# A store moved ahead of the first weight slot in one DMA queue, and a line copy moved behind the squares

## The chip, the cores and the metric

The kernel runs on one core of a Trainium2 chip. The metric is the device time of one execution in microseconds (us). Lower is better.

## The reference

The program chains two transformer blocks on one sequence of 256 tokens with model width 1024. The parts that the change touches lie at the very start:

```
h = rmsnorm(x, norm_mixer0); x = x + pool_mixer(h, pool_w) * pool_scale     # windows 2, 4, 8, 16
x = x + swiglu(rmsnorm(x, norm_ffn0), w_gate_up[0], w_down[0])               # D_FF = 2816
# then: attention with a relative position bias (16 heads), a second swiglu,
# and the second block, which starts from
mod = silu(c) @ ada_w + ada_b                                                # the "modulation", 6 x 1024
# sparse attention with its own position bias (8 heads), an RWKV branch, 64 experts, final norm
```

Both attentions add a bias that depends only on the distance of two positions, so one line of 512 values for each of the 24 heads is enough. The kernel computes these 24 lines once, at the start.

## The kernel before

**The ring.** All large weights pass through a ring of 11 slots in SBUF, 1536 KB each. `load(n)` (L512) starts the transfer of weight slot n (`ws`), and `load_ada(a)` (L516) that of modulation piece a (`ada`). Both are issued on SyncE's queue (SP), in the order in which they are written. The first loads are: the selector, `rel`, `vec`, `x`, `inv_count`, ada 0 and 1, `pool_w` (L520), ada 2 and 3, and `load(0)`. Then SP waits for `line_copied`, and issues the constants (L526), the store of the bias lines (L527), and `load(1)` to `load(6)`. The later loads each wait for a slot to become free.

**The bias lines.** TensorE (PE) multiplies `relw` by the selector into PSUM bank 7 (L799) and raises `pe_step`. ScalarE (ACT) copies the 24x512 result into `line_sb` in SBUF (L1426) and raises `line_copied`. SP then stores it to DRAM as `bias_line`, each of the 24 lines 32 times (24 x 32 rows of 2 KB, 1536 KB in all), and the end of that store raises `line_stored`. `line_sb` lies in scratch columns that the feed-forward stage uses again, so VectorE (DVE) waits for `line_stored` in `first_start`.

**ACT at the start.** It waits for `vec`, computes the sigmoid of `c` (L1423), loads the table of the square root (through a one-column activation, L1350), copies the lines (L1426), squares `x` in four parts for the norm (`norm_squares(0)`, L1366), and takes the root (L1369) when PE has summed the squares (`norm_sum(0)`, L693). After the pool mixer it runs `ffn_start` (L1376): it waits for weight slot 0 and rounds its gate and up parts to `gu_hi`. Then follow `norm_squares(1)` (L1364 to L1366), where parts 0 and 1 wait for the first two residuals of the pool mixer and parts 2 and 3 for the other two.

**PE at the start.** It runs the line product, `norm_sum(0)`, then (behind waits for the gated `c` and for `line_copied`) six of eight chunks of modulation group 0 (L792), the pool mixer (L811), the last two chunks, `norm_sum(1)`, four clearing products (L699) and the feed-forward stage (L715 to L717). That stage runs over 22 steps; each needs one weight slot, its rounded part `gu_hi` by ACT and the remainder `slot_lo` by DVE (L1759).

**DVE before the feed-forward stage** is written out by hand in `first_start`:

```
pool_residual(0)
pool_residual(1)
split()                      # waits for gu_hi of slot 0, L1759
dve.wait_ge(line_stored, 16)
h_lo_pair(0)                 # L1768
pool_residual(2)             # L1885
h_lo_pair(1)
pool_residual(3)
h_lo_pair(2)
h_lo_pair(3)
add_modulation(0)            # waits for the constants, L1843
```

Of the kernel before, what the change touches and what calls it, by code (L numbers as in the profile page):

```python
# [12 lines left out]
ACT = mybir.ActivationFunctionType  # L13
# [5 lines left out]
T = 256  # L19
# [5 lines left out]
HEADS_1, HEADS_2, HEAD = 16, 8, 64  # L25
# [12 lines left out]
SHIFTS = 32  # L38
# [110 lines left out]
def build(nc, xT, vec, consts, selector, inv_count, pool_w, ws, ada, rel, lora, router, router_bias, experts, final_row, out):  # L149
    bias_line = nc.dram_tensor("bias_line", (HEADS_1 + HEADS_2, SHIFTS, 2 * T), F32, kind="Internal").ap()  # L150
# [3 lines left out]
    with ExitStack() as ctx:  # L154
        def sb(name, shape, dt=F32):
            return ctx.enter_context(nc.sbuf_tensor(name, shape, dt))

        def sem(name):
            return ctx.enter_context(nc.semaphore(name))
# [12 lines left out]
        small = sb("small", [P, 72])  # L172
# [5 lines left out]
        B = [banks[:, i, :] for i in range(8)]  # L178

        def view(lo, *dims, base=scr):  # L180
            n = int(np.prod(dims))
            v = base[:, lo:lo + n]
            if len(dims) == 2:
                return v.rearrange("p (a b) -> p a b", a=dims[0])
            if len(dims) == 3:
                return v.rearrange("p (a b c) -> p a b c", a=dims[0], b=dims[1])
            return v
# [5 lines left out]
        def slot(n):  # L193
            return ring[:, PLACE[n] * SLOT:(PLACE[n] + 1) * SLOT]

        def vcol(name, c):
            return vecs[:, VEC[name][0] + c:VEC[name][0] + c + 1]
# [6 lines left out]
        eps, gn_eps, eps_squared = small[:, 0:1], small[:, 1:2], small[:, 36:37]  # L204
# [40 lines left out]
        line_sb, sel_sb = view(13952, 2 * T), view(0, 2 * T)  # L245
# [109 lines left out]
        ones_ready, pe_step, line_copied, line_stored, bias_loaded = (sem(s) for s in ("ones_ready", "pe_step", "line_copied", "line_stored", "bias_loaded"))  # L355
# [148 lines left out]
        def _(sp):  # L504
# [6 lines left out]
            def load(n):  # L511
                sp.dma_start(slot(n), ws[n]).then_inc(landed[PLACE[n]], 16)  # L512

            def load_ada(a):
                p = ADA_PLACE[a]
                sp.dma_start(ring[:, p * SLOT:(p + 1) * SLOT], ada[a]).then_inc(landed[p], 16)  # L516
# [3 lines left out]
            sp.dma_start(poolw, pool_w).then_inc(pool_loaded, 16)  # L520
            load_ada(2)
            load_ada(3)
            load(0)
            sp.wait_ge(line_copied, 1)
            heads = HEADS_1 + HEADS_2
            sp.dma_start(con[:], consts).then_inc(const_loaded, 16)  # L526
            sp.dma_start(bias_line, line_sb[0:heads, :].unsqueeze(1).broadcast_to([heads, SHIFTS, 2 * T])).then_inc(line_stored, 16)  # L527

            def load_after(n, signal, value):
                sp.wait_ge(signal, value)  # L530
# [816 lines left out]
        def _(act):  # L1347
            def load_table(func):

                nc.scalar.activation(small[:, 60:61], eps, func)  # L1350

            def norm_squares(k, weight=None, before_last=None):
                if k:
                    load_table(ACT.Sqrt)
                for g in range(4):
                    if before_last is not None and g == 3:
                        before_last()
                    if k == 0:
                        act.wait_ge(x_loaded, 16)
                    else:  # L1360
                        act.wait_ge(x_ready, X_BASE[k] + g + 1)
                    if weight is not None:

                        nc.scalar.activation(h_hi[:, 2 * g, :], x[:, 2 * g, :], ACT.Copy, scale=vcol(weight, 2 * g))  # L1364
                        nc.scalar.activation(h_hi[:, 2 * g + 1, :], x[:, 2 * g + 1, :], ACT.Copy, scale=vcol(weight, 2 * g + 1)).then_inc(h_hi_ready, 1)
                    nc.scalar.activation(sq[:, 2 * g:2 * g + 2, :], x[:, 2 * g:2 * g + 2, :], ACT.Square).then_inc(sq_ready, 1)  # L1366
                act.wait_ge(ss_ready, k + 1)
                bank, floor = (B[7], eps_squared) if k == 4 else (B[6], eps)
                nc.scalar.activation(rt[:], bank[:, 0:T], ACT.Sqrt, scale=1.0 / D, bias=floor).then_inc(rt_ready, 1)  # L1369
                if k in (1, 3, 6):  # L1370
                    load_table(ACT.Silu if k < 6 else ACT.Sigmoid)
# [29 lines left out]
            def attention_steps(n0, oT, ex, pts, o_banks):  # L1401
# [16 lines left out]

                return exponentials, outputs, turned_weights

            act.wait_ge(ones_ready, 1)
            act.wait_ge(vec_loaded, 16)
            nc.scalar.activation(csig, vecs[:, VEC["c"][0]:VEC["c"][1]], ACT.Sigmoid).then_inc(csil_ready, 1)  # L1423
            load_table(ACT.Sqrt)
            act.wait_ge(pe_step, 1)
            nc.scalar.activation(line_sb[0:HEADS_1 + HEADS_2, :], B[7][0:HEADS_1 + HEADS_2, :], ACT.Copy).then_inc(line_copied, 1)  # L1426
            norm_squares(0)

            act.wait_ge(pool_d, 4)
            ffn_start(S_FFN1)  # L1430
            norm_squares(1, "norm_ffn0")
            ffn(S_FFN1, 0)

# [8 lines left out]

            first_parts(v_hi[0], 0, 2)
            norm_squares(2)
            for c in range(0, KC, 2):
                act.wait_ge(h_ready, H_BASE[2] + c + 2)
# [1009 lines left out]
```

## Time and profile before

| what | value |
|---|---|
| time, median of 3 runs | 1399.37 us (1398.36 to 1400.15) |
| the profiled execution, its own time | 1400.87 us |
| its span | 1399.2 us |
| PE, DVE, ACT busy | 95%, 48%, 37% of the span |
| start of the feed-forward stage on PE | 46.1 us after the span's start |

Times in the rows are counted from the start of the span. In rows of a timeline the first number is the start, the second the time from the start to the end of what is merged in the row. "SPq" is SyncE's DMA queue; its rows show how long an issue took, not the transfer.

### The profile page before, as it was taken

How to read it: one execution, taken by the hardware profiler on the slowest of the kernel's cores; microseconds unless marked ns; L12 is line 12 of the kernel's file. 1: busy time of each engine (PE TensorE's matmuls, PEld its weight loads, DVE VectorE, ACT ScalarE, POOL GpSimd, SP SyncE). 2: the span in 40 equal slices, each digit the busy share in tenths (PEclk: the TensorE clock that was granted, in tenths of full speed). 3: DMA queues.
4: the chain of work that ended last, by engine and by line, in shares of the span. 5: the costliest groups of instructions: out<-in, count | busy, mean ns of one | idle time of the engine just before them, and what ended most of it. 6: DMA issues, size and time to landing. Idle time of an engine off the chain costs nothing.

```text
span 1399.2 us, 24627 instructions
## 1 busy us (share of the span) xinstructions
PE 1330.1 (95%) x10580; PEld 1013.9 (72%) x10580; DVE 678.1 (48%) x1075; ACT 510.9 (37%) x829; POOL 197.9 (14%) x96
## 2 busy tenths in 40 slices
PE   5899999999999999999997889999999999999997
PEld 3899999988899999799895789744444444444433
DVE  6665665666666665788985443511121112212113
ACT  2433433556533333467454442222222222222212
POOL 0000000000000000376781663000000000000002
PEclk9999999999999999999999999999999999999999
DMA  9965455745455336452316035349999999999994
GB/s 370 408 271 185 176 185 217 302 130 215 168 182 188 148 123 231 193 215 96 138 46 271 3 118 225 122 193 423 423 426 426 423 428 426 422 428 424 422 426 174
DMA packets 37507, 363.43 MB, mean 260 GB/s; under 512 B 5027, under 2 KB 6179, under 8 KB 8740
## 3 DMA queue, kind: packets, MB, share of 16 engines
q1 hardware_dynamic: 36692, 359.56, 63.8%
q0 software_dynamic: 720, 2.46, 0.9%
q8 instruction: 77, 1.26, 0.4%
q14 instruction: 18, 0.15, 0.0%
HBM read 359.32 MB, written 2.69 MB: 259 GB/s over the span
## 4 chain that ended last, share of the span: by engine, by line
PE 82%; DVE 8%; ACT 3%; DMA 3%; POOL 2%; issue 1%; SPq 0%; DVEq 0%; POOLq 0%; ACTq 0%
PE banks L1289 16%; PE banks L715 13%; PE banks L717 13%; PE banks L716 13%; PE banks L1314 8%; PE banks L1240 4%; PE banks L1249 4%; DMA bias_line<-scr 2%; POOL slot_lo L627 2%; PE banks L693 1%; PE banks L704 1%; PE banks L1255 1%; DMA scr<-bias_line 1%; PE banks L1063 1%; DVE ring L2077 1%
## 5 line engine op out<-in xcount | busy, mean ns | idle before, releaser
L715 PE MATMUL banks<-h_hi,gu_hi 128*128 128x256 f32 x704 | 199.5, 283 | 0.0
L717 PE MATMUL banks<-h_hi,slot_lo 128*128 128x256 f32 x704 | 199.2, 283 | 0.0
L716 PE MATMUL banks<-h_lo,gu_hi 128*128 128x256 f32 x704 | 199.2, 283 | 0.0
L717 PE MATMUL banks<-slot_lo,slot_lo 128*128 128x256 f32 x480 | 136.3, 284 | 0.0
L715 PEld LDWEIGHTS banks<-h_hi,gu_hi 128*128 128x128 f32 x704 | 135.2, 192 | 0.7 <-DVE slot_lo L1759 0.5
L716 PEld LDWEIGHTS banks<-h_lo,gu_hi 128*128 128x128 f32 x704 | 135.2, 192 | 0.0
L717 PEld LDWEIGHTS banks<-h_hi,slot_lo 128*128 128x128 f32 x704 | 135.2, 192 | 0.0
L2313 DVE TENSOR_TENSOR out_lo<-banks,out_hi 128x512 fp32r<-128x512 f32 x62 | 42.9, 692 | 185.0 <-ACT out_hi L1701 185.0
L1314 PE MATMUL banks<-ring,scr 128*64 128x512 f32 x512 | 116.9, 598 | 1.9 <-ACT scr L1695 1.9
L1289 PE MATMUL banks<-ring,scr 128*64 128x512 f32 x512 | 112.6, 592 | 0.0
L1289 PE MATMUL banks<-ring 128*64 128x512 f32 x512 | 112.6, 592 | 0.0
L1759 DVE TENSOR_TENSOR slot_lo<-ring,gu_hi 128x2048 fp32r<-128x2048 f32 x44 | 100.7, 2292 | 14.4 <-ACT gu_hi L1380 14.0
L1392 ACT ACTIVATE scr<-scr 128x256 f32<-128x256 f32 x44 | 18.4, 418 | 236.1 <-DVE scr L1788 236.1
L2291 DVE TENSOR_TENSOR scr<-banks,scr 128x256 f32<-128x256 f32 x32 | 13.6, 425 | 184.1 <-ACT scr L1688 184.1
L715 PE MATMUL banks<-act_hi,down_hi 128*128 128x256 f32 x352 | 99.9, 284 | 2.6 <-DVE slot_lo L1759 2.6
L716 PE MATMUL banks<-act_lo,down_hi 128*128 128x256 f32 x352 | 99.6, 283 | 0.0
L717 PE MATMUL banks<-act_hi,slot_lo 128*128 128x256 f32 x352 | 99.6, 283 | 0.0
L627 POOL TENSOR_TENSOR slot_lo<-ring,win_hi 128x1024 fp32r<-128x1024 f32 x20 | 48.4, 2426 | 314.4 <-ACT win_hi L1508 314.4
L717 PEld LDWEIGHTS banks<-slot_lo,slot_lo 128*128 128x128 f32 x480 | 92.2, 192 | 0.0
L1289 PEld LDWEIGHTS banks<-ring,scr 128*64 128x64 f32 x512 | 36.7, 137 | 73.3 <-issue 73.3
L1289 PEld LDWEIGHTS banks<-ring 128*64 128x64 f32 x512 | 36.8, 137 | 73.0 <-issue 73.0
L1688 ACT ACTIVATE scr<-banks 128x256 f32<-128x256 f32 x32 | 12.3, 385 | 208.5 <-PE banks L1289 208.5
(420 smaller groups left out, 2985.3 us busy)
## 6 DMA issues: line engine op xcount, KB each, us to landing
ring<-experts SPq DMA_DIRECT2D x64, 2048.0 KB, 10.9
ring<-ws SPq DMA_DIRECT2D x77, 1536.0 KB, 7.2
ring<-experts SPq DMA_DIRECT2D x64, 1024.0 KB, 11.0
ring<-ada SPq DMA_DIRECT2D x16, 1536.0 KB, 7.0
ring<-experts SPq DMA_DIRECT2D x1, 3072.0 KB, 10.1
scr<-bias_line POOLq DMA_DIRECT2D x4, 512.0 KB, 8.0
bias_line<-scr SPq DMA_DIRECT2D x1, 1536.0 KB
x<-xT SPq DMA_DIRECT2D x1, 1024.0 KB, 5.3
```

Of the source, the lines that this page charges most:

```text
L627: nc.gpsimd.tensor_tensor(dst, src, hi.bitcast(F32), ALU.subtract).then_inc(win_w_lo, 1)
L693: mm = nc.tensor.matmul(bank[:, 0:T], weights(c), sq[:, c, :], start=(c == 0), stop=(c == KC - 1))
L715: nc.tensor.matmul(out, hi, move_hi, start=start, stop=False, skip_group_check=True)
L716: nc.tensor.matmul(out, hi, move_lo, start=False, stop=False, skip_group_check=True)
L717: return nc.tensor.matmul(out, lo, move_hi, start=False, stop=stop, skip_group_check=True)
L1240: mm = nc.tensor.matmul(bank, tok[:, tb, step * P:(step + 1) * P], pick[buf][:, tb, :], start=(n == 0 and tb == 0), stop=(n == 1 and tb == ...
L1249: mm = nc.tensor.matmul(B[2 * tb + half], spread[k % 2][:, tb * P:(tb + 1) * P], part[:, half * 512:(half + 1) * 512], start=False, stop=F ...
L1289: mm = nc.tensor.matmul(B[4][CAP * j:CAP * (j + 1), :], gathered_h[o][:, c, at:at + CAP], unit(u)[:, c * 512:(c + 1) * 512], start=(c == 0 ...
L1314: mm = nc.tensor.matmul(B[6 + half][CAP * j:CAP * (j + 1), :], act_pt[:, f, CAP * j:CAP * (j + 1)], unit(u)[:, lo:lo + 512], start=(f == 0 ...
L1392: nc.scalar.activation(gated[:, s % 2, :], gated[:, s % 2, :], ACT.Silu).then_inc(sig_ready, 1)
L1759: nc.vector.tensor_tensor(slot_lo[PLACE[base + s]][:, lo:to], slot(base + s)[:, lo:to], hi.bitcast(F32), ALU.subtract).then_inc(signal, 1)
L2313: ins = nc.vector.tensor_tensor(out_lo[part], B[6 + half], out_hi[part].bitcast(F32), ALU.subtract)
```

## The change

On SP the store of the bias lines goes directly behind ada 3, ahead of `load(0)`; the wait for `line_copied` goes with it, so that `load(0)` and the constants are now issued behind that wait. The constants now come last of the three. On ACT a one-column sigmoid runs before the wait for `vec`, so that the table is loaded while that transfer is under way. The copy of the lines moves from ahead of the four squares to behind them, ahead of the wait for the summed squares.

```
@@ SP
             load_ada(2)
             load_ada(3)
-            load(0)
             sp.wait_ge(line_copied, 1)
             heads = HEADS_1 + HEADS_2
+            sp.dma_start(bias_line, line_sb[0:heads, :].unsqueeze(1).broadcast_to([heads, SHIFTS, 2 * T])).then_inc(line_stored, 16)
+            load(0)
             sp.dma_start(con[:], consts).then_inc(const_loaded, 16)
-            sp.dma_start(bias_line, line_sb[0:heads, :].unsqueeze(1).broadcast_to([heads, SHIFTS, 2 * T])).then_inc(line_stored, 16)
@@ ACT
-            def norm_squares(k, weight=None, before_last=None):
+            def norm_squares(k, weight=None, before_last=None, before_root=None):
...
                     nc.scalar.activation(sq[:, 2 * g:2 * g + 2, :], x[:, 2 * g:2 * g + 2, :], ACT.Square).then_inc(sq_ready, 1)
+                if before_root is not None:
+                    before_root()
                 act.wait_ge(ss_ready, k + 1)
...
+            def copy_lines():
+
+                act.wait_ge(pe_step, 1)
+                nc.scalar.activation(line_sb[0:HEADS_1 + HEADS_2, :], B[7][0:HEADS_1 + HEADS_2, :], ACT.Copy).then_inc(line_copied, 1)
+
             act.wait_ge(ones_ready, 1)
+            nc.scalar.activation(small[:, 61:62], eps, ACT.Sigmoid)
             act.wait_ge(vec_loaded, 16)
             nc.scalar.activation(csig, vecs[:, VEC["c"][0]:VEC["c"][1]], ACT.Sigmoid).then_inc(csil_ready, 1)
             load_table(ACT.Sqrt)
-            act.wait_ge(pe_step, 1)
-            nc.scalar.activation(line_sb[0:HEADS_1 + HEADS_2, :], B[7][0:HEADS_1 + HEADS_2, :], ACT.Copy).then_inc(line_copied, 1)
-            norm_squares(0)
+            norm_squares(0, before_root=copy_lines)
```

## Rows read from the trace of the kernel before

**Rows 1.** The chain of work that ended last, stretch 0 to 60 us.
```profile
7.63 31.09 DMA bias_line<-scr
38.75 0.88 DVE h_lo L1768 x2
...
41.93 3.67 PE banks L693 x8
```

**Rows 2.** The waits of all engines, stretch 0 to 120 us: total, times, longest.
```profile
ACT gu_hi L1376 <- DVE scr L1879: 16.9, 1, 16.9
...
DVE h_lo L1768 <- DMA bias_line<-scr: 3.7, 1, 3.7
```

**Rows 3.** Timeline of ACT, stretch 0 to 14 us.
```profile
3.74 1.28 ACT L1423 ACT_TABLE_LOAD   x1 [3.74 <-DMA vecs<-vec]
...
5.26 1.28 ACT L1350 ACT_TABLE_LOAD   x1
...
6.67 0.57 ACT L1426 ACTIVATE scr<-banks 24x512 f32<-24x512 f32 x1
7.46 2.19 ACT L1366 ACTIVATE scr<-x 128x512 f32<-128x512 f32 x4 [0.22 <-DMA x<-xT]
13.47 0.47 ACT L1369 ACTIVATE rt<-banks,small 128x256 f32<-128x256 f32 x1 [3.83 <-PE banks L693]
```

**Rows 4.** DMA issues, stretch 5.9 to 6.2 us: issues, KB, us to landing.
```profile
ring<-ada SPq DMA_DIRECT2D x1, 1536.0 KB, 20.5
ring<-ws SPq DMA_DIRECT2D x1, 1536.0 KB, 23.7
```

**Rows 5.** DMA issues, stretch 7.2 to 7.5 us, the constants.
```profile
con<-consts SPq DMA_DIRECT2D x1, 752.5 KB, 24.6
```

**Rows 6.** DMA issues, stretch 8.6 to 9 us, weight slot 1.
```profile
ring<-ws SPq DMA_DIRECT2D x1, 1536.0 KB, 35.9
```

**Rows 7.** Timeline of SP's queue, stretches 5.3 to 6.3 and 7.2 to 9 us.
```profile
4.82 1.08 SPq L516 DMA_DIRECT2D ring<-ada  x2
5.94 0.49 SPq L512 DMA_DIRECT2D ring<-ws  x1
...
7.26 0.33 SPq L526 DMA_DIRECT2D con<-consts  x1
7.63 0.93 SPq L527 DMA_DIRECT2D bias_line<-scr  x1
8.62 19.31 SPq L512 DMA_DIRECT2D ring<-ws  x1
```

**Rows 8.** Timelines of ACT and DVE, stretch 28 to 47 us.
```profile
30.84 1.91 ACT L1376 ACTIVATE gu_hi<-ring 128x2048 fp32r<-128x2048 f32 x1 [16.89 <-DVE scr L1879]
...
34.87 0.62 ACT L1366 ACTIVATE scr<-x 128x512 f32<-128x512 f32 x1
...
42.84 0.61 ACT L1366 ACTIVATE scr<-x 128x512 f32<-128x512 f32 x1
...
32.78 2.29 DVE L1759 TENSOR_TENSOR slot_lo<-ring,gu_hi 128x2048 fp32r<-128x2048 f32 x1 [0.41 <-ACT gu_hi L1376]
...
43.76 0.56 DVE L1843 TENSOR_TENSOR banks<-banks,con 128x384 f32<-128x384 f32 x1
```

**Rows 9.** Timeline of PE, stretch 30 to 46.8 us.
```profile
35.47 1.99 PE L693 MATMUL banks<-scr,ones 128*128 128x256 f32 x8
...
45.40 1.08 PE L699 MATMUL banks<-zeros 128*128 128x512 bf16 x4
46.12 0.47 PE L715 MATMUL banks<-h_hi,gu_hi 128*128 128x256 f32 x1
```

**Rows 10.** Busy time by stretch; last come PE's clock, DMA share and GB/s.
```profile
16.00:25.90 9.90, 4.28 (x32) 1.01 (x32) 9.73 (x13) 0.00 (x0) 0.00 (x0) 0.83 1.01 429
...
31.90:38.70 6.80, 5.57 (x35) 3.46 (x33) 2.77 (x3) 3.58 (x8) 0.00 (x0) 1.00 1.01 325
...
42.50:45.80 3.30, 3.30 (x10) 2.19 (x9) 2.36 (x6) 1.11 (x4) 0.00 (x0) 0.55 1.01 428
```

**Rows 11.** Busy time of the first eleven feed-forward steps, 46 to 132 us.
```profile
46.00:132.00 86.00, 86.00 (x718) 85.88 (x716) 54.95 (x71) 33.33 (x33) 0.00 (x0) 1.00 0.73 287
```

**Rows 12.** The waits of PE, stretch 46 to 400 us, the two longest of six.
```profile
PE banks L755 <- ACT ring L1399: 2.4, 1, 2.4
PE banks L715 <- DVE slot_lo L1759: 1.3, 2, 0.7
```

## The prediction

> **What bounds the kernel now.** The first question is which wait ends last before PE starts the feed-forward stage at 46.1 us. The chain of work that ended last answers it: from 7.63 to 38.73 it runs through one transfer, the store of the bias lines, then through h_lo and the residuals on DVE, the squares on ACT and the sum on PE [rows 1]. The table of waits gives the size of it: DVE stands still for 3.7 us at the store and for nothing else in this stretch, while ACT's wait of 16.9 us ahead of gu_hi is put down to DVE's pool mixer, not to the weights [rows 2]. Behind 46.1 us PE is busy without a break, 86.00 of 86.00 us [rows 11], and up to 400 us its waits are short ones for ACT and DVE; none is for a transfer [rows 12]. So a start that moves by some us moves everything behind it by as much, since later loads are released by PE's progress. Only the first 46 us have to be worked out.
>
> **The DMA queue, which decides.** From issue and time to landing: ada 3 was issued at 5.45 (the second of the two issues that end at 5.90) and landed at 5.45 + 20.5 = 25.95; weight slot 0 at 5.94 + 23.7 = 29.64 [rows 4, 7]; the constants at 7.26 + 24.6 = 31.86 [rows 5]; the store at 38.73, where DVE goes on [rows 1]; slot 1 at 8.62 + 35.9 = 44.52 [rows 6]. They land in the order of issue, and the DMA share is full all along [rows 10]: this is one line of transfers, with nobody idle. The steps between landings are what each costs: slot 0 3.7 us, the constants 2.2, the store 38.73 - 31.86 = 6.9, slot 1 behind the store 5.8. The store is thus nearly twice as dear as a load of the same 1536 KB, and the rate falls from 429 to 325 GB/s while it runs [rows 10].
>
> The Trainium skill ("DMA: Bandwidth & Descriptors", Why a DMA increments its semaphore by 16 and not by 1) says that a transfer is spread over the largest number of engines, up to 16, that divides its slowest dimension. By that rule 24 lines use 12 engines while the other four go ahead with the next load. No row here shows single engines; the dear store and the slow slot behind it fit the rule, and the slot still lands only when the last engine is through.
>
> **The edits on ACT: nothing.** The early sigmoid takes a table load of 1.28 us out from behind the wait for vec, so the square root's table is ready by about 5.3 instead of 6.5 us. But the squares start at 7.46 because x lands then, 0.22 us after the copy of the lines had ended, so the earlier table gives nothing and the copy had cost nothing [rows 3]. Behind the squares (7.46 + 2.19 = 9.65) the copy takes 0.57 and ends at 10.2. The root waits for PE until 13.47, which covers it by 3.2 us; without that cover it would cost 0.57. PE asks for line_copied and the gated c only behind the first sum, at 13.4, so neither 10.2 nor the earlier c matters. One more one-column activation of 0.2 us lies in the wait for vec.
>
> **The later issue on SP: nothing.** The wait for line_copied now ends at 10.2 instead of about 7.2, and slot 0, the constants and slots 1 to 6 are queued behind it. Engines that still work on ada 0 to ada 3 until 25.95 hide that. SP's issue can block: slot 1's took 19.31 us behind the store, from 8.62 to 27.93 [rows 7], and slot 0's may now do so too. At 27.93 slot 0, the constants and the store were not yet through; the same backlog is reached one load (3.7 us) and the constants (2.2) earlier, about 22, still ahead of 25.95. If it were not, slot 0 would be later, not earlier.
>
> **What goes and what comes.** The store starts at 25.95 instead of 31.86 and ends at 25.95 + 6.9 = 32.8. DVE's wait of 3.7 us goes away entirely. But slot 0 comes behind the store: with the price of an undisturbed load at 32.8 + 3.7 = 36.5, with that of the slot that followed the store in this trace at 32.8 + 5.8 = 38.6. ACT's gu_hi ran from 30.84, when the pool mixer released it; slot 0 had been there for 1.2 us. Now it waits for the slot. Behind it on ACT stand h_hi and all squares of norm 1, behind it on DVE the remainder of slot 0, and behind that all h_lo pairs and the last two residuals.
>
> From the start S of gu_hi to the first h_lo: 1.91 on ACT, then DVE's remainder from 32.78 to 35.07, so S + 4.25 in all (30.84 to 35.07 is 4.23) [rows 8]. Before, h_lo began at 38.75. Break-even is S = 38.75 - 4.25 = 34.5. With S = 36.5 h_lo begins at 40.75, **+2.0 us**; with S = 38.6 at 42.85, **+4.1**. I take S = 38.0, nearer to the slot that really ran behind this store than to the undisturbed one: 42.25, **+3.5**. The rest of the way, h_lo to first product (46.12 - 38.75 = 7.4 us), is the same work; ACT has the squares of parts 0 and 1 done at S + 4.65 (34.87 + 0.62 - 30.84), before the third residual comes at about S + 4.25 + 1.7 for part 2. The constants land at about S + 2.2 = 40.2, in time for DVE (43.76 + 3.5) [rows 8]. Slot 1 lands at 44.5 as before, since the same bytes are ahead of it, and is wanted later.
>
> **PE's clock, both signs.** PE idled from 37.46 (35.47 + 1.99) to 41.93 and then had half clock: the granted clock from 42.5 to 45.8 is 0.55, the 1.2 GHz level, and back at full at 46 [rows 9, 10, 11]. Eight products of the sum took 1.99 us at full clock and the last four alone, from 43.5 (squares end 42.84 + 0.61) to 45.6, 2.1 us at half, so about 1.1 us on the path is the clock's. Now PE has nothing from 35.5 to S + 3.3, the first squares: over 5 us. If the low stretch then comes and goes before the last sum, 1.1 us is won; if a stretch as long as the one in the trace (3.3 us) falls on the feed-forward products, half of it, 1.7 us, is lost. I take neither.
>
> **Sum.** The profiled execution took 1400.87, its span 1399.2: 1400.87 + 3.5 = 1404.4. It lies 1.5 above the median of the runs, so against 1399.37 the forecast is **1402.9**. 0.2% is 2.8 us, about what a measurement of this kernel can tell from no change.
>
> **The rivals.**
> 1. *Weights late (forecast)*: +2.0 to +4.1, 1401.4 to 1403.5. Chance 0.70. About three in ten of it stay within 0.2%.
> 2. *The store is only as dear as a load where it now stands* (3.7 us instead of 6.9). Slot 0 then lands at 25.95 + 3.7 + 3.7 = 33.35, h_lo begins at 37.6, -1.15, about 1398.2; with the clock's 1.1 as well 1397.1. With 5.4 us, halfway, it is +0.5. For it speaks that nothing else ties the price to the place; against it, that the rate fell at once with the store. Chance 0.13, nearly all of it within 0.2%.
> 3. *The other side: slot 0 doesn't wait for the store.* If engines served the two side by side so that slot 0 were there by 31, the whole 3.7 us go, perhaps with the clock's 1.1: 1394.6 to 1395.7. It becomes faster by over 0.2% only for S below 34.5 - 2.8 = 31.7. Against it stand five landings in the order of issue. Chance 0.05.
> 4. *The clock on top*: S near 38.6 and a low stretch in the feed-forward start, 4.1 + 1.7 = +5.8, 1405.2. The longer idle time speaks for it, the quick return to full clock at 45.9 against it. Chance 0.12.
>
> **Numbers.** Slower by over 0.2%: 0.7 x 0.7 + 0.12 = 0.61. Within: 0.21 + 0.12 = 0.33. Faster: 0.05 + 0.01 = 0.06. The range runs from 1400.0 (case 1 and the dear half of case 2, with the spread of the runs) to 1405.0 (most of case 4).
>
> **What the profile after would show.** The store's wait gone from DVE; in its place ACT's gu_hi waiting for ring<-ws until 36.5 to 38.6 (today 30.84), and DVE's remainder waiting for gu_hi for some 6 us. Slot 0 landing 10 to 12 us after ada 3, slot 1 at 44.5. The line copy at 9.65 and the root unmoved at 13.5. The feed-forward stage starting at 48 to 50.5 instead of 46.1, and full PE behind it. Wrong would be: slot 0 there before 34.5, a store much shorter than 6.9 us, or a later stage that gives the shift back.

## The result and the profile after

The changed kernel takes 1403.80 us (median of 6 runs, 1400.90 to 1405.99), the kernel before 1399.76 us (6 runs, 1397.81 to 1400.17). The ratio is 1.0034, 95% interval 1.0022 to 1.0047: slower, by 4.0 us between the medians. The forecast was 1402.9, +3.5.

The profiled execution of the changed kernel is the fastest of its six, 1400.90 us with a span of 1399.2 us, and so no longer than the profiled one before. The start shows the loss, a later stage shows why this one execution hides it.

First the start: the chain of work that ended last, stretch 0 to 60 us, of the changed kernel.

```profile
2.13 4.89 DMA x<-xT
7.04 2.19 ACT scr L1366 x4
9.23 0.48 ACT scr L1426
9.73 0.93 SPq L525
10.71 27.69 DMA ring<-ws
38.49 1.91 ACT gu_hi L1378
...
42.64 0.87 DVE h_lo L1774 x2
43.51 0.79 DVE x L1891 x2
```

Where the chain went through the store until 38.73 [rows 1], it now goes through slot 0's load until 38.4. The waits of all engines, stretch 0 to 120 us:

```profile
ACT gu_hi L1378 <- DMA ring<-ws: 24.8, 1, 24.8
...
DVE slot_lo L1765 <- ACT gu_hi L1378: 8.3, 1, 8.3
```

DVE's wait of 3.7 us for the store [rows 2] has left the list, and one of 8.3 us for gu_hi has come, behind an ACT that waits for the slot. The timelines of ACT, of DVE and of PE, one fence each, show the stretch behind it:

```profile
38.49 1.91 ACT L1378 ACTIVATE gu_hi<-ring 128x2048 fp32r<-128x2048 f32 x1 [24.82 <-DMA ring<-ws]
```

```profile
40.43 2.29 DVE L1765 TENSOR_TENSOR slot_lo<-ring,gu_hi 128x2048 fp32r<-128x2048 f32 x1 [8.33 <-ACT gu_hi L1378]
```

```profile
47.39 1.13 PE L693 MATMUL banks<-scr,ones 128*128 128x256 f32 x4 [0.44 <-ACT scr L1366]
...
49.03 0.47 PE L715 MATMUL banks<-h_hi,gu_hi 128*128 128x256 f32 x1
```

gu_hi starts 7.65 us later than in [rows 8], h_lo at 42.64 instead of 38.75 (+3.9), the feed-forward stage at 49.03 instead of 46.12 (+2.9) [rows 9]. The difference between +3.9 and +2.9 is PE's clock: the last four products of the sum take 1.13 us here, where they took 2.1. SP's queue, 0 to 60 us:

```profile
9.73 0.93 SPq L525 DMA_DIRECT2D bias_line<-scr  x1
10.71 11.68 SPq L512 DMA_DIRECT2D ring<-ws  x1
22.44 0.67 SPq L527 DMA_DIRECT2D con<-consts  x1
```

and the landings of slot 0 (issued at 10.71, stretch 10.8 to 11.2), the constants (22.44) and slot 1 (23.16):

```profile
ring<-ws SPq DMA_DIRECT2D x1, 1536.0 KB, 27.7
...
con<-consts SPq DMA_DIRECT2D x1, 752.5 KB, 17.8
...
ring<-ws SPq DMA_DIRECT2D x1, 1536.0 KB, 20.8
```

Ada 3 landed at 26.5 (issued at 5.28, 21.2 us to landing). Slot 0 lands at 38.4, the constants at 40.2 and slot 1 at 44.0. Slot 0's issue is blocked for 11.68 us, until 22.4, as slot 1's was for 19.31 [rows 7].

Where this execution gives it back: the bias tiles' loads on POOL, released by PE's progress, started at 273.9 before and at 276.8 after (+2.9), those on SP at 623.7 and 626.8 (+3.1). So the shift goes through undiminished up to there. Behind that one line of PE's small products is enough. The row gives the shortest, median and longest duration in ns and then the starts of the first and the last product (first the kernel before, then the changed one):

```profile
L1051 PE MATMUL banks<-scr,ring x320: 218/218/366, 782.2 to 803.9; 64*64 64x64 f32 x160
```

```profile
L1051 PE MATMUL banks<-scr,ring x320: 218/218/267, 785.0 to 804.5; 64*64 64x64 f32 x160
```

The first of them starts 2.8 us later, the last only 0.6 us later. The stretch 783 to 790 has a granted clock of 0.53 before (the 1.2 GHz level) and 1.00 after (2.4 GHz):

```profile
783.00:790.00 7.00, 5.71 (x164) 5.75 (x165) 3.11 (x5) 2.14 (x3) 4.41 (x3) 0.53 0.01 2
```

```profile
783.00:790.00 7.00, 4.70 (x232) 4.48 (x234) 3.33 (x5) 2.32 (x4) 2.11 (x2) 1.00 0.02 5
```

In all ten executions of the experiments below the same stretch has a granted clock of 1.00 too, and these products take 19.5 to 19.8 us from the first start to the last, against 21.7 in the profiled execution before. So it is that one execution of the kernel before that lost about 2 us here, and the change has no part in it; the other five runs of the changed kernel (1403.4 to 1406.0) keep the loss. One profiled execution against another would have read as no change at all.

### The profile page after: what moved, and what is told of

It reads as the page before. It is cut to its first block, busy times and chain, and to the rows that moved or that the text cites. A ratio compares the mean times of both kernels' runs of the same rounds, so it can differ in the third digit from the quotient of the medians.

```text
span 1399.2 us, 24627 instructions
## 1 busy us (share of the span) xinstructions
PE 1328.1 (95%) x10580; PEld 1011.3 (72%) x10580; DVE 678.1 (48%) x1075; ACT 511.0 (37%) x830; POOL 197.9 (14%) x96
## 4 chain that ended last, share of the span: by engine, by line
PE 82%; DVE 8%; ACT 3%; DMA 3%; POOL 2%; issue 1%; SPq 0%; DVEq 0%; POOLq 0%; ACTq 0%
PE banks L1289 16%; PE banks L715 13%; PE banks L717 13%; PE banks L716 13%; PE banks L1314 8%; PE banks L1240 4%; PE banks L1249 4%; DMA ring<-ws 2%; POOL slot_lo L627 2%; PE banks L704 1%; PE banks L1255 1%; PE banks L693 1%; DMA scr<-bias_line 1%; DVE ring L2083 1%; PE banks L792 1%
## 5 line engine op out<-in xcount | busy, mean ns | idle before, releaser
L1765 DVE TENSOR_TENSOR slot_lo<-ring,gu_hi 128x2048 fp32r<-128x2048 f32 x44 | 100.7, 2292 | 22.4 <-ACT gu_hi L1382 14.0
## 6 DMA issues: line engine op xcount, KB each, us to landing
ring<-experts SPq DMA_DIRECT2D x64, 1024.0 KB, 10.8
```

Of the source, the lines that this page charges most:

```text
L1765: nc.vector.tensor_tensor(slot_lo[PLACE[base + s]][:, lo:to], slot(base + s)[:, lo:to], hi.bitcast(F32), ALU.subtract).then_inc(signal, 1)
```

## The experiments

Seven of the ten kernels tell of the change, three of the price of the store. "Before" in each ratio is the kernel before on the same chip.

**The order on SP alone.** ACT as before; on SP (`<the store>` stands for the `dma_start` of the bias lines):

```
             load_ada(3)
-            load(0)
             sp.wait_ge(line_copied, 1)
             heads = HEADS_1 + HEADS_2
+            <the store>
+            load(0)
             sp.dma_start(con[:], consts)...
-            <the store>
```

> Theory (weight slot 0 behind the store decides): ACT is as before, so the copy of the lines ends at about 7.2 and the store is issued at about 7.3, but slot 0 still lands at 36.5 to 38.6, gu_hi starts there, the feed-forward stage starts at 48.5 to 49.5 and the time is that of the changed kernel, 3 to 4.5 us over the kernel before. Rival (the later line copy and the later issues on SP cost the time): slot 0 lands clearly before 36, the feed-forward stage starts at about 46 and the time is within 1 us of the kernel before.

1403.06 us, ratio 1.0036 (1.0022 to 1.0049), 3.3 us over the kernel before by medians: the loss of the change, as far as the intervals can tell. ACT's timeline:

```profile
38.19 1.91 ACT L1376 ACTIVATE gu_hi<-ring 128x2048 fp32r<-128x2048 f32 x1 [23.34 <-DMA ring<-ws]
```

The feed-forward stage starts at 49.88. The rival is out.

**The part on ACT alone.** SP's order as before; the early sigmoid and the copy behind the squares as in the change.

> Theory: the store issued at about 9.7 behind slot 0 and the constants is still ahead of its turn in the queue, lands at 38.4 to 38.9, DVE waits for it 3.7 us, the feed-forward stage starts at 46.1 and the time is within 1 us of the kernel before. Rival (the later line copy and issues cost): the store lands 2 us or more later and the feed-forward stage starts at 48 or later.

1399.30 us, ratio 0.9998 (0.9989 to 1.0007): nothing, as expected. The start itself was off the expectation, at 44.80 instead of 46.1, and DVE's wait for the store was 1.3 us, not 3.7. DVE's timeline shows that it was not the store that came much earlier, but DVE's own work that came later:

```profile
34.03 0.88 DVE L1891 SCALAR_TENSOR_TENSOR x<-banks,vecs,x 128x256 f32<-128x256 f32 x2 [1.95 <-PE banks L811]
34.83 2.28 DVE L1765 TENSOR_TENSOR slot_lo<-ring,gu_hi 128x2048 fp32r<-128x2048 f32 x1
38.40 0.88 DVE L1774 SCALAR_TENSOR_TENSOR h_lo<-x,vecs,h_hi 128x256 fp32r<-128x256 f32 x2 [1.30 <-DMA bias_line<-scr]
```

In this execution the pool mixer on PE took 10.03 us (7.14 in the profiles of the kernel before and of the changed one): the granted clock from 28 to 34 us was 0.56, where those two had 1.00. The last sum ran at full clock (1.13 us). Whatever set the clock so in this one execution, the median of the 12 runs agrees with the kernel before.

**Slot 0, store, constants.** ACT as in the change; on SP the store moves only ahead of the constants:

```
             load(0)
             sp.wait_ge(line_copied, 1)
             heads = HEADS_1 + HEADS_2
+            <the store>
             sp.dma_start(con[:], consts)...
-            <the store>
```

> Theory: slot 0 lands at about 29.6 and gu_hi starts at about 30.6 as before; the store begins there instead of behind the constants, so it lands at about 36.5, 2.2 us earlier; DVE's wait falls from 3.7 to about 1.5 us; the feed-forward stage starts at 43.9, or 42.8 if the last sum of squares runs at full clock. Time 2.2 to 3.3 us under the kernel before. Rival (the store's place doesn't matter, its wait is hidden or returns behind the start): no difference beyond 1 us.

1396.57 us, ratio 0.9981 (0.9972 to 0.9990), 3.2 us under the kernel before. The feed-forward stage starts at 43.26. DVE's timeline:

```profile
36.86 0.88 DVE L1774 SCALAR_TENSOR_TENSOR h_lo<-x,vecs,h_hi 128x256 fp32r<-128x256 f32 x2 [1.86 <-DMA bias_line<-scr]
```

DVE goes on at 36.86 instead of 38.75: 1.9 of the 2.2 us expected, and about 1 us more from a last sum at full clock. An early store is worth something, as long as slot 0 is ahead of it.

**The wait at its last use.** Queue and ACT as in the kernel before; `line_sb` is not written over until the first activation product, so DVE can wait later:

```
                 split()
-                dve.wait_ge(line_stored, 16)
                 h_lo_pair(0)
...
                 add_modulation(0)
+                dve.wait_ge(line_stored, 16)
```

> Queue and ACT as before, DVE's wait for the store moved behind the h_lo pairs and the modulation. Theory: the store still lands at 38.7, nobody stands still for it, h_lo begins at 35.1 and the feed-forward stage starts at 42.4, or 41.3 with the sum at full clock; time 3.7 to 4.8 us under the kernel before. Rival (something else, such as slot 1 at 44.5 or the remainder of the weights, takes the place of the wait): the feed-forward stage starts earlier but PE stops again within its first steps, and less than 2 us is left.

1395.87 us, ratio 0.9980 (0.9969 to 0.9992), 3.9 us under the kernel before. The start is at 42.82 (expected 41.3 to 42.4), in an execution in which PE's pool mixer took 8.54 us and gu_hi began only at 32.17. PE's waits up to 400 us are those of [rows 12] with 3.0 instead of 2.4 at the top, so nothing of that size took the place of the wait.

**The same edit on the changed kernel.**

> The changed kernel with DVE's wait for the store moved behind the h_lo pairs and the modulation, the same edit that gave 3 to 4 us on the kernel before. Theory: with the store ahead of slot 0 DVE stands still for gu_hi, not for the store, so the edit gives nothing: gu_hi at about 38.3, feed-forward start at 48.5 to 49.5, time within 1 us of the changed kernel (about 1403.5). Rival (the store still holds DVE back in the changed kernel): 3 us or more under it.

1403.11 us, ratio 1.0022 to before (1.0010 to 1.0034): the edit that was worth 3.9 us leaves this kernel 0.7 us under the changed one by medians. They come from different batches; by the two ratios (1.0022 and 1.0034) it is 1.7 us, and their intervals overlap, so a gain isn't shown. The waits agree with none: DVE doesn't wait for the store in the changed kernel, so the edit has nothing to take away. ACT waits for slot 0 until 38.81. PE's timeline shows the clock's other face:

```profile
46.14 3.78 PE L693 MATMUL banks<-scr,ones 128*128 128x256 f32 x8 [0.96 <-ACT scr L1366]
49.71 1.56 PE L699 MATMUL banks<-zeros 128*128 128x512 bf16 x4
50.92 0.47 PE L715 MATMUL banks<-h_hi,gu_hi 128*128 128x256 f32 x1
```

With gu_hi only 0.3 us later than in the changed kernel's profile, the start is 1.9 us later, since the last sums run at half clock: the granted clock from 46 to 49 us is 0.50 here and 1.00 there.

**Sixteen lines first.** The changed kernel with the store cut in two: the 16 lines of the first attention ahead of slot 0, the other 8 directly behind it; DVE and POOL wait for both.

```
+            sp.dma_start(bias_line[0:HEADS_1], line_sb[0:HEADS_1, :].unsqueeze(1).broadcast_to([HEADS_1, SHIFTS, 2 * T])).then_inc(line_stored, 16)
             load(0)
+            sp.dma_start(bias_line[HEADS_1:heads], line_sb[HEADS_1:heads, :].unsqueeze(1).broadcast_to([HEADS_2, SHIFTS, 2 * T])).then_inc(line_stored, 16)
```

> The changed kernel with only the 16 lines of the first attention stored ahead of slot 0 and the other 8 lines stored directly behind it. Theory (slot 0's landing follows what the store ahead of it costs): 16 lines take 3.4 to 4.7 us instead of 6.9 to 7.3, slot 0 lands 2.5 to 3.9 us earlier, at 34.6 to 36, gu_hi starts there; the second part of the store is through at 38 to 41, and DVE may wait for it 0 to 2 us. Feed-forward start 45.5 to 47.5, time 1399 to 1402. Rival (slot 0 is late because SP issues it late, at 22.4): slot 0 at 38.4 as in the changed kernel.

1407.02 us, ratio 1.0072 (1.0051 to 1.0092). A miss of both: slot 0 did land at 38.5 (10.54 + 28.0), which the rival gave, but SP had issued it at 10.54 without being blocked, so its reason is wrong as well: an early issue doesn't bring the slot earlier. SP's queue, and the busy time of two stretches in which the first part is stored (last column GB/s):

```profile
10.54 0.62 SPq L512 DMA_DIRECT2D ring<-ws  x1
```

```profile
25.80:26.80 1.00, 0.00 (x0) 0.00 (x0) 0.97 (x2) 0.00 (x0) 0.00 (x0) 0.50 0.93 106
27.00:32.00 5.00, 3.99 (x12) 3.36 (x13) 4.86 (x9) 0.00 (x0) 0.00 (x0) 0.61 0.92 103
```

103 GB/s, with the DMA engines 0.92 busy on average: storing 16 lines 32 times takes no less time than storing 24 lines 32 times. From the landing of ada 3 to that of slot 0 it is 12.9 us here (25.6 to 38.5) and 11.9 in the changed kernel (26.5 to 38.4). The bytes (1024 against 1536 KB) don't set the price. The second part then held DVE until 45.28, and the feed-forward stage started at 52.39.

**Sixteen copies.** The changed kernel with `SHIFTS = 16`: all 24 lines, each stored 16 times, and the bias tiles loaded in eight parts instead of four.

> The changed kernel with each of the 24 lines stored 16 times instead of 32 (SHIFTS = 16; the bias tiles are then loaded in eight parts instead of four). Theory (slot 0 comes when the store ahead of it is through, and the store's time goes by the copies of one line): store 2.7 to 3.6 us instead of 7.3, slot 0 at 33 to 34.8 instead of 38.4, feed-forward start at 43.5 to 46, time 1396 to 1400 if the eight loads are hidden. Rival (slot 0 is late for another reason than the store's length): slot 0 at 37 or later, time 1402 or more.

1406.40 us, ratio 1.0060 (1.0041 to 1.0080), and yet the start is what the theory gave, or 0.2 us earlier. ACT and PE:

```profile
32.75 1.91 ACT L1378 ACTIVATE gu_hi<-ring 128x2048 fp32r<-128x2048 f32 x1 [17.62 <-DMA ring<-ws]
```

```profile
43.30 0.47 PE L715 MATMUL banks<-h_hi,gu_hi 128*128 128x256 f32 x1
```

Half the copies let gu_hi start 5.7 us earlier and move the feed-forward start from 49.03 to 43.30. The condition in the expectation failed: the eight loads of the bias tiles are not hidden. The waits of the stretch 240 to 330 us:

```profile
DVE scr L1822 <- DMA scr<-bias_line: 10.8, 1, 10.8
...
PE banks L755 <- ACT ring L1401: 10.2, 1, 10.2
```

DVE waited 3.2 us and PE 2.6 us there in the changed kernel.

**The copies apart in DRAM.** The changed kernel with `bias_line` laid out copy by line instead of line by copy (the store's target is a rearranged view, the load's strides follow).

> The changed kernel with the order of the DRAM copy turned from line by copy to copy by line, so that the 32 copies of a line lie 48 KB apart and no longer one behind the other; source, bytes and number of rows are the same. If the store is slow because each line's rows go to one place in DRAM, it now runs faster, in 4 to 5.5 us, slot 0 lands at 35 to 36.5 and the time falls by 2 to 3 us against the changed kernel. Rival (it is the reading of one SBUF row over and over, or the number of rows of a line): store 7.3 us, slot 0 at 38.4, time within 1 us of the changed kernel.

1404.29 us, ratio 1.0035 (1.0022 to 1.0048), gu_hi at 38.80: no effect. In the changed kernel the store begins fast and then drops (GB/s, last column):

```profile
26.10:28.60 2.50, 1.90 (x9) 1.73 (x10) 2.43 (x5) 0.00 (x0) 0.00 (x0) 1.00 1.04 404
30.10:32.60 2.50, 2.50 (x14) 2.19 (x12) 2.00 (x5) 0.00 (x0) 0.00 (x0) 1.00 1.05 285
```

The same with the copies apart, 379 and 280:

```profile
26.10:28.60 2.50, 0.58 (x2) 0.52 (x3) 2.40 (x5) 0.00 (x0) 0.00 (x0) 0.50 1.00 379
30.10:32.60 2.50, 2.50 (x7) 1.96 (x7) 2.47 (x5) 0.00 (x0) 0.00 (x0) 0.50 1.05 280
```

and with 16 copies it is over before it can drop:

```profile
26.10:28.10 2.00, 0.00 (x0) 0.00 (x0) 1.93 (x4) 0.00 (x0) 0.00 (x0) 0.50 1.11 443
```

**Two further versions.** All four pool residuals ahead of the remainder of slot 0, on top of the late wait:

> Kernel before with DVE's wait at its last use and with all four pool residuals ahead of the remainder of slot 0. Theory: the squares of parts 2 and 3 no longer wait for DVE behind the remainder, ACT ends them at about 38.1, the sum ends at about 39.2 and the feed-forward stage starts at about 40, bounded by DVE's h_lo pairs at 39.5; time 1 to 2.5 us under that of the kernel with the moved wait alone, 5 to 6.5 under the kernel before. Rival (PE has not finished the pool mixer in time, above all at half clock, so DVE waits for it and the remainder is late): no gain beyond 0.5 us over the moved wait alone.

1396.51 us, ratio 0.9979 (0.9970 to 0.9989): no better than the late wait alone, as the rival had it. DVE waited for PE's pool mixer (10.03 us in this execution) three times between the four residuals (1.95, 0.85 and 0.85 us), the remainder began at 38.52 and the start was at 43.28.

And the best order together with 16 copies:

> Slot 0, store, constants in this order, with each line stored 16 times. Theory: slot 0 at 29.6, the store through at 32.3 to 33.3, ahead of DVE's need at 35.1, so no wait for a transfer is left in this stretch; h_lo at 35.1 to 36.5, feed-forward start at 41.3 to 43, time 3.5 to 5 us under the kernel before and 0.5 to 1.5 us under the same order with 32 copies. Rival (the eight loads of the bias tiles come late and hold up the attention): the same early start, but a longer wait for the bias later, and no gain over 32 copies.

1404.58 us, ratio 1.0034 (1.0022 to 1.0046). DVE waits for no transfer between 30 us and the feed-forward stage, as the theory had it, but the start is at 43.18, no earlier than with 32 copies (43.26), in an execution with a pool mixer of 9.93 us; later DVE waits 11.7 us for the bias tiles: the rival's case.

## Why the prediction was right

**What bounds the start.** Right, and shown twice: taking the wait away moved the kernel before by -3.9 us and its start by -3.3, while the changed kernel's time hardly moved. One reading went too far: "none is for a transfer" of PE's waits up to 400 us. The longest (2.4 us for ACT at L755) seems to hang on one, the load of the bias tiles, for which DVE waits 3.0 us in the kernel before: with 16 copies DVE's wait grew to 10.8 us and PE's to 10.2. That load is released by PE's progress, so the shift still passes through it, as forecast.

**The ACT edits and the later issue cost nothing.** Right: the part on ACT alone gives 0.9998. The copy started at 9.13 (9.65 forecast, since x landed 0.4 us earlier), the root at 13.19. Slot 0's issue was free at 22.4, where the backlog argument had put it at about 22, and with sixteen lines first an issue that was over at 11.2 brought the slot no earlier. What "what goes and what comes" attributes to the queue is the effect: SP's order alone gives 1.0036 (the changed kernel 1.0034).

**Slot 0 behind the store.** S was forecast as 38.0, between 36.5 and 38.6; it was 38.49, 38.19, 38.81 and 38.80 in four executions with this order. The landing by the price of the slot that really ran behind the store (38.6) was the better one, partly by luck: ada 3 landed at 26.1 to 26.9 in these executions and not at 25.95, and slot 0 came 11.7 to 12.6 us behind it, between the 10.6 and the 12.7 that the two prices give. From S to h_lo it took 4.15 us against 4.25, so h_lo came 3.9 us later in the profiled execution, against the 3.5 forecast. That the medians differ by 4.0 is no sharper a test of the sum, since the clock spreads the starts between +2.9 and +4.8. DVE's wait for gu_hi was 8.3 us and not "some 6": with S = 38.0 the sum's own numbers give about 7.5. The constants landed at 40.2, as forecast, and nobody waited for them.

**The clock.** The forecast took neither sign. In the profiled execution the win came (last sum 1.13 us, start +2.9); in others with this order it did not (starts at 49.88, 50.92 and 50.92, +3.8 to +4.8 against 46.12). Case 4, a low stretch within the feed-forward stage, can be seen in part where the order on SP was changed alone. There the last sum took 1.65 us and the first products were slower too, with a granted clock of 0.67 from 49 to 52 us (1.00 in the changed kernel):

```profile
49.88 0.78 PE L715 MATMUL banks<-h_hi,gu_hi 128*128 128x256 f32 x1
50.46 0.42 PE L716 MATMUL banks<-h_lo,gu_hi 128*128 128x256 f32 x1
```

These starts spread over 1.9 us, the runs of the changed kernel over 5.1 us; what makes up the rest no profile shows run by run. That the half clock of later stages does it, like the stretch at 783 us, is argued and not shown.

**The rivals.** Slot 0 did wait for the store, and the two took 11.9 us behind ada 3, where rival 2 needed 7.4, so rivals 2 and 3 are out. The shift passed through: +2.9 at 46, +2.9 at 274, +3.1 at 624; in the three other executions with this order the loads at 274 started 4.2 to 4.8 us later. One of the prediction's signs of being wrong, a later stage that gives the shift back, did show in the profiled pair, at 783 us; it was the clock of the one execution before, as shown above.

**What was argued and not shown.** The prediction took 3.7 us as the price of a load and 6.9 us as that of the store without knowing why the store is dear, and named the rule on 12 engines as fitting. The Trainium skill's rule ("DMA: Bandwidth & Descriptors", Why a DMA increments its semaphore by 16 and not by 1) gives 16 lines 16 engines with 32 rows each, half of the 64 rows on each of 12; by it alone the first part of the cut store should have taken about half as long. Slot 0 landed no earlier, so the spread over engines doesn't explain the price. The number of copies of one line does set it: with 16 copies of 24 lines the store is short, while a third fewer bytes with 32 copies changed nothing. The place of the copies in DRAM doesn't set it. Whether the limit is the repeated reading of one SBUF row, or how many rows of a line may be under way, stays open: no run stored different rows in the same number.

## What to carry to other kernels

In a queue that is served in order and never empty, moving a transfer forward takes its whole price from every transfer that it passes, and here somewhat more: slot 0 landed 8.8 us later and the constants 8.4, for a store priced at 6.9. Look at who waits for those, and compute the landing from the measured steps between landings, above all for what follows a store. Before a transfer is moved, ask whether the wait can move: here what writes over the stored lines ran only at 53.85 us in the kernel before (act_hi on DVE), 15 us behind the wait, and one moved line was worth as much as the best order of the queue (3.9 and 3.2 us, not told apart by the intervals). And a single profile can hide 3 us that the runs show; compare the stage, then the runs.

## What the runs showed of the hardware

- A store that writes each SBUF row 32 times costs about 7 us with 24 rows, and no less with 16 rows (slot 0 landed 11.9 and 12.9 us behind ada 3). With 24 rows the rate was 404 GB/s in the stretch 26.1 to 28.6 us and 285 in 30.1 to 32.6; with 16 rows it was 106 already from 25.8 to 26.8 and then stayed at 103. With 16 copies of 24 rows it was 443 from 26.1 to 28.1.
- PE's half clock in the first 50 us differed between executions of these kernels, whose program on PE is the same. The pool mixer took 7.14 us where the granted clock from 28 to 34 us was 1.00, about 8.5 where it was 0.74 to 0.76, and about 10 where it was 0.51 to 0.59. The last sum of squares took 1.1 to 2.1 us. Among the four executions with the store ahead of slot 0 the feed-forward start spread over 1.9 us.
- With eight loads of the bias tiles in place of four, issued on POOL, the longest took 16.6 us from issue to landing, against 10.9, and DVE's wait for them grew from 3.2 to 10.8 us.
